# Gate panel ahead of the first mixing tile, sample rows in four parts, two weight panels scaled before the second norm

## The chip, the core and the metric

One Trainium2 chip, of which the kernel uses one core. The metric is the time of one execution on the device in microseconds (us), lower is better. The core has TensorE (PE, matmuls; PEld are its weight loads), VectorE (DVE), ScalarE (ACT), GpSimd (POOL) and SyncE (SP, which here issues the DMAs), each with a queue of its own that it works through in order; they wait for one another by semaphores.

## What is computed

One inference step of a two-layer decoder trunk in float32 for 512 prompt tokens and 32 sample tokens (8 sequences of 4), 544 columns in all, model width 1024. Layer 0 is a gated mixer, layer 1 stick-breaking attention over a shared K and V; behind each stands a gated embedding. The part that the change touches, shortened:

```python
def chunk_gmlp(xn, w_in, ln_g, ln_b, w_s, b_s, w_out):      # layer 0; xn = rms_norm(h)
    u, v, gate = jnp.split(xn @ w_in, 3, axis=-1)           # each 2048 wide
    v = layer_norm(v, ln_g, ln_b)                           # for the sample rows also an output
    s = jnp.einsum('gts,bnsgc->bntgc', causal(w_s), chunks(v)) + b_s   # 8 groups, chunks of 128
    return (u * s * jax.nn.silu(gate)) @ w_out, v

def per_layer_embed(h, p_i, w_ple_i, g_ple_i, w_gate_i):
    gate = jax.nn.sigmoid(rms_norm(h, g_ple_i) @ w_gate_i)
    return h + (p_i @ w_ple_i) * gate

# after layer 0:  k, v = split(rms_norm(h, g_kv) @ w_kv);  layer 1:  q, gate = split(rms_norm(h, g) @ w_in_b)
```

## The kernel before, in words

All activations lie transposed, features on the partitions, the 544 tokens along the free axis. The weights come as panels of 1024 x 128 through a ring of four slots (`raw`): SyncE loads a panel, ScalarE makes its high part (`w_hi`, L832), VectorE the rest (`w_lo`, L1605), and `gemm` on TensorE multiplies it in 48 matmuls (eight row blocks, three products of high and low parts, two halves of the tokens). Three panels are split ahead (`AHEAD`). A panel's result lies in one of two accumulators (`acc`), and a panel that takes an accumulator waits until VectorE has read the one before it there. The panels from `END_PL0` on (K, V, q and gate of the attention layer) are also multiplied by a gain before the split: `scale_next` on GpSimd, L678.

Layer 0 first computes the 16 value panels and turns them to token rows (`v_nat`), with the statistics of the LayerNorm. Then come 16 mixing tiles in two halves of eight. A tile has a u panel and a gate panel, 128 features each. In the order of TensorE: gemm u, `spatial` (L1273), gemm gate. `spatial` multiplies the normalised value rows of the tile (`vhat`, made by `normalise` on ScalarE, L910) with the mixing matrix. VectorE, in order: split a panel, evict u into `u_r` (L1797), prepare the bias `bs_ln` (L1801), evict the mixed values as `s_t` (L1806, L1808), split a panel, evict the gate into `g_r` (L1814), make the low part of the product (`lo_x`, L1631). ScalarE in `mix_tile`: two high parts, the Silu on `g_r` (L926), `normalise` for the next tile, the high part of the product (`act_hi`, L930). GpSimd in `mix`: `u_r` times `s_t` (L740), then times `g_r` into `s_t` (L743, semaphore `y_made`).

The normalised value rows of the sample tokens are an output, `v_out`, 32 x 2048: ScalarE makes it (L906) before `vhat` of tile 0; GpSimd multiplies it by the LayerNorm gain and adds the bias (L729, L731), in one instruction each, before it enters `mix`; SyncE stores it after the first half (L532). The gain and the bias rows (`lng_bc`, `lnb_bc`) lie in memory that the products of the tiles overwrite later.

The embedding of layer 0 (`embed`) runs over eight rows of h. For each row VectorE evicts the gate, splits a panel, makes `act_lo` of the row before, multiplies and adds to h (L1848, L1605, L1631, L1855, L1857); GpSimd adds the square of each row of h to a sum (`squares`: L709, L712) and scales the first three panels of the attention layer between the rows. The square of row 7 ends the sum. TensorE adds it over the partitions inside the first K panel (L1196), ScalarE and VectorE make the inverse root with a Newton step of three instructions (L1658 to L1660), and the first results of the attention layer are evicted with it (`kt_t`, L1932, which TensorE then turns, L1334). GpSimd scales the following panels in a loop behind the last square.

## Time and profile before

| | |
|---|---|
| median of three runs | 1089.46 us (1089.18 to 1092.33) |
| the profiled execution | 1088.64 us, span 1086.9 us |
| mean granted TensorE clock | 0.961 of full speed |
| TensorE busy | 1033.2 us, 95% |
| VectorE, ScalarE, GpSimd busy | 593.6 us, 431.5 us, 230.4 us |
| the chain that ended last | TensorE 90%, VectorE 5%, ScalarE 2% |

The span runs from the first to the last instruction; the profiled execution's own time is 1.7 us longer than it. The rows below carry times in us from the start of the span. A wait in brackets behind an instruction is the idle time of its engine before it, and what ended it. The granted clock of TensorE has two levels, 1.00 (2.4 GHz) and 0.50 (1.2 GHz); a value in between in a window means that both occurred in it.

### The profile page before, as it was taken

To read this page: it belongs to the slowest core of one execution; us is meant where nothing else is said; L and a number is where in the kernel's file an instruction comes from. 1 tells how busy PE (TensorE), PEld (TensorE's weight loads), DVE (VectorE), ACT (ScalarE), POOL (GpSimd) and SP (SyncE) were. 2 spreads that over 40 slices of the span, in tenths; PEclk is the share of its full clock that TensorE was granted. 3 is DMA by queue.
4 is the path that set the end of the run, shared out by engine and by line. 5 is a ranking of instruction groups with operands and counts; after the bars stand their busy time and mean duration, and the time that the engine had idled before them with its cause. 6 is when DMAs were issued, how large, how long until landed. Compare 5 with 4: busy or idle time off the path is not lost.

```text
span 1086.9 us, 20219 instructions
## 1 busy us (share of the span) xinstructions
PE 1033.2 (95%) x7960; PEld 950.8 (87%) x7960; DVE 593.6 (55%) x821; ACT 431.5 (40%) x654; POOL 230.4 (21%) x196
## 2 busy tenths in 40 slices
PE   6999989999999999999999999999968999899996
PEld 6889979999999999999888888888846766689996
DVE  6544454444334446665658887788773333256634
ACT  5111144443123333332256657766672322223411
POOL 2000042221022222525522222230001000014231
PEclk8999989999999999999999999999976899889998
DMA  9322212223222233322122222322145777603202
GB/s 258 98 78 78 77 40 77 77 77 107 83 86 80 80 90 89 94 79 78 58 78 59 83 73 81 90 60 77 39 175 214 257 271 276 214 21 98 59 1 83
DMA packets 148268, 111.28 MB, mean 102 GB/s; under 512 B 3971, under 2 KB 138259, under 8 KB 148115
## 3 DMA queue, kind: packets, MB, share of 16 engines
q1 hardware_dynamic: 148210, 110.49, 33.0%
q8 instruction: 39, 0.64, 0.2%
q14 instruction: 19, 0.15, 0.0%
HBM read 103.53 MB, written 6.95 MB: 102 GB/s over the span
## 4 chain that ended last, share of the span: by engine, by line
PE 90%; DVE 5%; ACT 2%; issue 1%; DMA 1%; POOL 0%; DVEq 0%; SPq 0%; ACTq 0%; POOLq 0%
PE acc L1154 65%; PE acc L1457 2%; PE ob_pair L1381 2%; PE ob_pair L1310 2%; PE zb_pair L1515 2%; PE zb_pair L1279 1%; PE ob_pair L1471 1%; PE acc L1367 1%; PE acc L1356 1%; PE zb_pair L1356 1%; PE zb_pair L1506 1%; PE zb_pair L1367 1%; PE zb_pair L1480 1%; PE zb_pair L1491 1%; DVE vt L1713 1%
## 5 line engine op out<-in xcount | busy, mean ns | idle before, releaser
L1154 PE MATMUL acc<-act_hi,w_hi 128*128 128x272 f32 x1904 | 404.1, 294 | 8.6 <-DVE act_lo L1634 4.2
L1154 PE MATMUL acc<-act_hi,w_lo 128*128 128x272 f32 x1904 | 394.8, 289 | 0.0
L1154 PE MATMUL acc<-act_lo,w_hi 128*128 128x272 f32 x1904 | 394.5, 289 | 0.0
L1154 PEld LDWEIGHTS acc<-act_hi,w_hi 128*128 128x128 f32 x1904 | 299.7, 189 | 14.1 <-issue 9.1
L1154 PEld LDWEIGHTS acc<-act_lo,w_hi 128*128 128x128 f32 x1904 | 300.8, 189 | 0.0
L1154 PEld LDWEIGHTS acc<-act_hi,w_lo 128*128 128x128 f32 x1904 | 299.0, 190 | 0.0
L832 ACT ACTIVATE w_hi<-raw 128x1024 fp32r<-128x1024 f32 x120 | 125.2, 1048 | 149.0 <-PE acc L1154 144.0
L1605 DVE TENSOR_TENSOR w_lo<-raw,w_hi 128x1024 fp32r<-128x1024 f32 x120 | 155.9, 1300 | 15.7 <-ACT w_hi L832 14.3
L678 POOL TENSOR_TENSOR raw<-raw,cols 128x1024 f32<-128x1024 f32 x32 | 67.8, 2121 | 155.7 <-DMA raw<-in_w_kv_dram 83.1
L1883 DVE TENSOR_TENSOR_SCAN absz<-relz,absz 128x128 f32<-128x128 f32 (+3 forms) x64 | 65.2, 1060 | 1.6 <-ACT absz L999 1.6
L740 POOL TENSOR_TENSOR u_r<-u_r,s_t 128x544 f32<-128x544 f32 x16 | 36.2, 2266 | 134.6 <-DVE s_t L1808 134.6
L1006 ACT ACTIVATE wts<-relz,bias 128x128 f32<-128x128 f32 (+3 forms) x64 | 32.5, 554 | 67.4 <-DVE relz L1885 67.3
L926 ACT ACTIVATE g_r<-g_r 128x544 f32<-128x544 f32 x16 | 10.5, 659 | 109.5 <-DVE g_r L1814 109.5
L1814 DVE TENSOR_TENSOR g_r<-acc,rinv 128x544 f32<-128x544 f32 x16 | 11.6, 724 | 56.6 <-PE acc L1154 56.6
L1641 DVE TENSOR_TENSOR h<-acc,h 128x544 f32 x24 | 17.4, 724 | 44.8 <-PE acc L1154 41.7
L709 POOL TENSOR_TENSOR sq_a<-h 128x544 f32<-128x544 f32 x21 | 23.0, 1094 | 86.1 <-DVE h L1857 61.6
L1713 DVE TENSOR_TENSOR vt<-acc,rinv 128x544 f32<-128x544 f32 x16 | 11.6, 724 | 53.4 <-PE acc L1154 53.4
L964 ACT ACTIVATE gate<-gate 128x544 f32<-128x544 f32 x16 | 10.6, 661 | 73.8 <-DVE gate L1848 73.8
L1457 PEld LDWEIGHTS acc<-ident,kpage 128*128 128x128 f32 x256 | 33.4, 161 | 7.1 <-issue 6.2
L1631 DVE TENSOR_TENSOR act_lo<-s_t,act_hi 128x544 f32 (+1 forms) x16 | 11.6, 725 | 51.0 <-ACT act_hi L930 51.0
L846 ACT ACTIVATE act_hi<-h,cols x16 | 12.0, 751 | 69.1 <-DVE h L1641 69.1
L1848 DVE TENSOR_TENSOR gate<-acc,rinv 128x544 f32<-128x544 f32 x16 | 11.6, 724 | 48.5 <-PE acc L1154 48.4
(249 smaller groups left out, 1260.9 us busy)
## 6 DMA issues: line engine op xcount, KB each, us to landing
raw<-in_w_in_a_dram SPq DMA_DIRECT2D x48, 512.0 KB, 4.1
kpage<-in_cache_k_dram SPq DMA_DIRECT2D x32, 512.0 KB, 5.9
vpage<-in_cache_v_dram SPq DMA_DIRECT2D x32, 512.0 KB, 5.4
raw<-in_w_out_a_dram SPq DMA_DIRECT2D x16, 512.0 KB, 3.9
raw<-in_w_ple_gate_dram SPq DMA_DIRECT2D x16, 512.0 KB, 3.8
raw<-in_w_kv_dram SPq DMA_DIRECT2D x16, 512.0 KB, 3.8
raw<-in_w_in_b_dram SPq DMA_DIRECT2D x16, 512.0 KB, 3.9
raw<-in_w_out_b_dram SPq DMA_DIRECT2D x8, 512.0 KB, 5.4
```

The costliest lines, as they stand in the source:

```text
L678: pool.tensor_tensor(raw[:, s, :, :], raw[:, s, :, :], gain[:, :, None].to_broadcast([P, KT, P]), ALU.mult).then_inc(raw_scaled, 1)
L709: pool.tensor_tensor(sq_scratch[0][:, :], hn, hn, ALU.mult).then_inc(sq_step, 1)
L740: pool.tensor_tensor(u_r[:, :], u_r[:, :], s_t[:, :], ALU.mult).then_inc(us_done, 1)
L832: nc.scalar.activation(w_hi[:, s, :, :], raw[:, s, :, :], ACT.Copy).then_inc(hi_made, 1)
L1006: nc.scalar.activation(wts[:, e, 0:w], relz[j % 2][:, e, 0:w], ACT.Exp, bias=bias_of(a, e))\
L1154: mm = pe.matmul(t[:, c, 0:TH], wt[:, s, kt, :], xt[:, kt, c * TH:(c + 1) * TH], start=start and kt == kts[0] and wt is w_hi and xt is xh, ...
L1310: mm = pe.matmul(t[:, c, 0:TH], wt[:, kt, cs], xt[:, kt, c * TH:(c + 1) * TH], start=kt == 0 and wt is wp_hi and xt is p_hi, stop=kt == PK ...
L1356: pe.matmul(z[:, e, 0:w], qt_t[r, par, j * P:(j + 1) * P], kt_t[r, par, 0:w], start=True, stop=False, skip_group_check=True)
L1457: mm = pe.transpose(t[:, m, g * P:(g + 1) * P], kpage[b % 2][:, g, (2 * two + m) * P:(2 * two + m + 1) * P], ident[:, :])
L1605: dve.tensor_tensor(w_lo[:, s, :, :], raw[:, s, :, :], w_hi[:, s, :, :].bitcast(F32), ALU.subtract)\
L1713: dve.tensor_tensor(halves(vt[:, k % 2, :]), both(t), halves(rinv[:, :]), ALU.mult)\
L1883: dve.tensor_tensor_scan(z, r, z, 0.0, ALU.add, ALU.add).then_inc(scanned, 1)
```

## The change

It does three things. In the first two mixing tiles, now written out ahead of the loop on TensorE and ScalarE, TensorE's order is gemm u0, gemm gate 0, spatial 0, gemm u1, spatial 1, gemm gate 1. The ScalarE instruction for `v_out` moves from before `vhat` of tile 0 to behind `vhat` of tile 1, inside tile 0. GpSimd treats the sample rows in four parts of 512 columns, one behind each of tiles 0 to 3 (also written out), and `lng_bc` gets a place that those tiles don't overwrite. And after the loop of `embed(0)`, before the square of row 7, GpSimd scales two more panels (`EARLY`), which the loop behind it then leaves out.

```diff
+EARLY = 2
@@ placement
         vt = place("vt", [P, 2, T], F32, at)
+        at = [x1_base + size([P, KT, T]) - size([NS, E_A])]
+        lng_bc = place("lng_bc", [NS, E_A], F32, at)
         ws_nat = place("ws_nat", [P, NG, P], F32, at)
         params = place("params", [N_COL, P], F32, at)
-        lng_bc = place("lng_bc", [NS, E_A], F32, at)
+        at = [at_x1[0] - size([NS, E_A])]
         lnb_bc = place("lnb_bc", [NS, E_A], F32, at)
@@ SyncE
-                    sp.wait_ge(vout_done, 1)
+                    sp.wait_ge(vout_done, 4)
@@ GpSimd
-            pool.wait_ge(vout_step, 1)
-            pool.tensor_tensor(v_out[:, :], v_out[:, :], lng_bc[:, :], ALU.mult).then_inc(vout_step, 1)
-            pool.wait_ge(vout_step, 2)
-            pool.tensor_tensor(v_out[:, :], v_out[:, :], lnb_bc[:, :], ALU.add).then_inc(vout_done, 1)
+            def sample_row(c):
+
+                cs = slice(c * (E_A // 4), (c + 1) * (E_A // 4))
+                if c == 0:
+                    pool.wait_ge(vout_step, 1)
+                pool.tensor_tensor(v_out[:, cs], v_out[:, cs], lng_bc[:, cs], ALU.mult).then_inc(vout_step, 1)
+                pool.wait_ge(vout_step, c + 2)
+                pool.tensor_tensor(v_out[:, cs], v_out[:, cs], lnb_bc[:, cs], ALU.add).then_inc(vout_done, 1)
+
                         pool.tensor_tensor(s_t[:, :], u_r[:, :], g_r[:, :], ALU.mult).then_inc(y_made, 1)
-
-                with repeat(pool, N_UG // SLOTS, (ytile, 2)):
+                        if peeled is not None:
+                            sample_row(peeled * 2 + k)
+
+                if hf == 0:
+                    turn(0)
+                    turn(1)
+                with repeat(pool, N_UG // SLOTS - (2 if hf == 0 else 0), (ytile, 2)):
                     turn()
@@ GpSimd, embed(layer), behind the loop over the rows
+                if layer == 0:
+                    for _ in range(EARLY):
+                        scale_next()
                 squares(KT - 1, True)
...
-            turns[0] = NP - 1
+            turns[0] = NP - 2
...
-            for _ in range(AHEAD + 1):
+            for _ in range(4 + AHEAD + 1 - EARLY):
                 scale_next()
@@ ScalarE
-            nc.scalar.activation(v_out[:, :], v_nat[0:NS, QB, :], ACT.Identity, bias=ln_s[0:NS, 3, QB:QB + 1],
-                                 scale=ln_s[0:NS, 2, QB:QB + 1]).then_inc(vout_step, 1)
...
                 if not last:
                     normalise(j + 1, 1 - k)
+                if first:
+                    nc.scalar.activation(v_out[:, :], v_nat[0:NS, QB, :], ACT.Identity, bias=ln_s[0:NS, 3, QB:QB + 1],
+                                         scale=ln_s[0:NS, 2, QB:QB + 1]).then_inc(vout_step, 1)
                 wait_apart(act, y_made, ytile.now())
...
+                if hf == 0:
+                    mix_tile(0, 0, 0, False, True)
+                    mix_tile(1, 1, 1)
+                with repeat(act, N_UG // SLOTS - 1, (panel, SLOTS), (ytile, 2), (accs, 4)) as i:
@@ TensorE
             for hf in range(HALF):
-                with repeat(pe, N_UG // SLOTS, (panel, SLOTS), (accs, 4), (ytile, 2)) as i:
+                if hf == 0:
+                    gemm(0)
+                    gemm(0)
+                    spatial(0, 0)
+                    gemm(0)
+                    spatial(1, 0)
+                    gemm(0)
+                with repeat(pe, N_UG // SLOTS - (1 if hf == 0 else 0), (panel, SLOTS), (accs, 4), (ytile, 2)) as i:
                     for k in range(2):
                         gemm(0)
-                        spatial(k, i + hf * (NG // 2))
+                        spatial(k, i + (1 if hf == 0 else NG // 2))
                         gemm(0)
```

## Rows read from the trace of the kernel before

**Rows 1.** Timeline, first tile: start us, us, engine, line, operation, count, [idle <-releaser].

```profile
143.97 0.16 DVE L1766 SCALAR_TENSOR_TENSOR ln_s<-mv,ln_s 128x5 f32<-128x5 f32 x1
144.16 2.09 ACT L906 ACTIVATE v_out<-v_nat,ln_s 32x2048 f32<-32x2048 f32 x1 [1.12 <-DVE ln_s L1766]
146.16 2.01 ACT L915 ACTIVATE vhat<-v_nat,ln_s 128x128 f32<-128x128 f32 x5
...
148.32 2.07 PE L1279 MATMUL zb_pair<-ws_t,vhat 128*128 x8 [4.40 <-ACT vhat L915]
...
150.92 5.44 POOL L731 TENSOR_TENSOR v_out<-v_out,lnb_bc 32x2048 f32<-32x2048 f32 x1
...
151.85 0.71 DVE L1797 TENSOR_TENSOR u_r<-acc,rinv 128x544 f32<-128x544 f32 x1
```

**Rows 2.** Windows: stretch, length, busy PE, PEld, DVE, ACT, POOL, clock, DMA, GB/s.

```profile
148.00:149.00 1.00, 0.68 (x3) 0.69 (x4) 0.00 (x0) 0.98 (x2) 1.00 (x1) 0.50 0.00 0
```

**Rows 3.** Chain that ended last: start, us, work; ten panels in a row.

```profile
246.13 60.34 PE acc L1154 x480
```

**Rows 4.** Timeline of TensorE: spatial matmuls of tiles 1 and 2.

```profile
163.99 1.05 PE L1279 MATMUL zb_pair<-ws_t,vhat 128*128 x8
...
177.45 1.05 PE L1279 MATMUL zb_pair<-ws_t,vhat 128*128 x8
```

**Rows 5.** Windows of the weight splits alone (L1605): DVE busy (count), clock, DMA.

```profile
0.00:137.00 137.00, 22.88 (x19) 0.98 0.42 117
```

**Rows 6.** Timeline, tile 0: first `s_t` instruction, and `vhat` of tile 1.

```profile
156.80 0.25 DVE L1806 SCALAR_TENSOR_TENSOR s_t<-ob_pair,cols,bs_ln 128x32 f32<-128x32 f32 x1 [0.26 <-DVE bs_ln L1801]
...
160.07 2.02 ACT L915 ACTIVATE vhat<-v_nat,ln_s 128x128 f32 x5
```

**Rows 7.** Timeline of GpSimd in tile 1 and VectorE in tile 3.

```profile
167.00 2.27 POOL L740 TENSOR_TENSOR u_r<-u_r,s_t 128x544 f32<-128x544 f32 x1 [5.34 <-DVE s_t L1808]
...
198.55 0.72 DVE L1814 TENSOR_TENSOR g_r<-acc,rinv 128x544 f32<-128x544 f32 x1 [4.07 <-PE acc L1154]
```

**Rows 8.** Timeline of the norm behind layer 0's embedding: GpSimd, VectorE, TensorE.

```profile
515.70 1.35 POOL L712 TENSOR_TENSOR sumsq<-sumsq,sq_a 128x544 f32<-128x544 f32 x1
...
518.34 1.21 DVE L1605 TENSOR_TENSOR w_lo<-raw,w_hi 128x1024 fp32r<-128x1024 f32 x1
519.69 0.73 DVE L1631 TENSOR_TENSOR act_lo<-h,act_hi 128x544 fp32r<-128x544 f32 x1
...
521.09 0.72 DVE L1857 TENSOR_TENSOR h<-h,gate 128x544 f32<-128x544 f32 x1
...
524.73 8.43 POOL L678 TENSOR_TENSOR raw<-raw,cols 128x1024 f32<-128x1024 f32 x4
...
524.83 1.18 PE L1196 MATMUL zb_pair<-sumsq,ones 128*128 128x272 f32 x4 [0.41 <-POOL sumsq L712]
534.65 0.66 PE L1334 MATMUL ob_pair<-ident,kt_t 128*128 128x128 f32 x4 [1.87 <-DVE kt_t L1932]
```

**Rows 9.** Timeline of SyncE: loads of the panels that follow.

```profile
504.89 7.93 SPq L477 DMA_DIRECT2D raw<-in_w_kv_dram  x2
```

**Rows 10.** Timeline two embedding rows earlier: a scale and the split issued beside it.

```profile
501.89 1.90 POOL L678 TENSOR_TENSOR raw<-raw,cols 128x1024 f32<-128x1024 f32 x1
...
503.30 1.56 DVE L1605 TENSOR_TENSOR w_lo<-raw,w_hi 128x1024 fp32r<-128x1024 f32 x1
```

**Rows 11.** One line, the second Newton instruction: ns shortest/median/longest of its three.

```profile
L1659 DVE SCALAR_TENSOR_TENSOR sumsq<-sumsq,ms x3: 724/726/2303, 466.7 to 1016.4; 128x544 f32<-128x544 f32 x3
```

**Rows 12.** Windows behind the wait for `kt_t`; columns as in rows 2.

```profile
535.00:536.00 1.00, 1.00 (x8) 1.00 (x7) 1.00 (x3) 0.00 (x0) 0.00 (x0) 0.67 0.00 0
...
538.00:539.00 1.00, 1.00 (x7) 1.00 (x7) 0.19 (x1) 0.00 (x0) 0.00 (x0) 0.62 0.96 281
```

**Rows 13.** Timeline of TensorE in the attention layer's last step.

```profile
800.31 0.44 PE L1367 MATMUL zb_pair<-ident,wts 128*128 128x128 f32 x2 [2.98 <-ACT wts L1006]
```

**Rows 14.** Window of TensorE there: stretch, length, busy, clock, DMA, GB/s.

```profile
800.00:801.00 1.00, 0.44 (x2) 1.00 0.56 221
```

More of the change, by code:

```diff
@@ L725, in _, with turn @@
                 .then_inc(bs_ready, 1)
-            pool.wait_ge(vout_step, 1)
-            pool.tensor_tensor(v_out[:, :], v_out[:, :], lng_bc[:, :], ALU.mult).then_inc(vout_step, 1)
-            pool.wait_ge(vout_step, 2)
-            pool.tensor_tensor(v_out[:, :], v_out[:, :], lnb_bc[:, :], ALU.add).then_inc(vout_done, 1)
             ytile = Count()
+            def sample_row(c):
[5 more added lines that the diff above has]
+                pool.tensor_tensor(v_out[:, cs], v_out[:, cs], lnb_bc[:, cs], ALU.add).then_inc(vout_done, 1)
             def mix(hf):
-                def turn():
+                def turn(peeled=None):
                     for k in range(2):
@@ L914, in normalise, with mix_tile @@
                     n = P if t < QB else NS
-                    ins = nc.scalar.activation(vhat[0:n, k, t, :], v_nat[0:n, t, bass.ds(j * P, P)], ACT.Identity,
+                    cs = slice(j * P, (j + 1) * P) if isinstance(j, int) else bass.ds(j * P, P)
+                    ins = nc.scalar.activation(vhat[0:n, k, t, :], v_nat[0:n, t, cs], ACT.Identity,
                                                bias=ln_s[0:n, 3, t:t + 1], scale=ln_s[0:n, 2, t:t + 1])
                 ins.then_inc(vh_made, 1)
-            def mix_tile(j, jy, k, last=False):
+            def mix_tile(j, jy, k, last=False, first=False):
                 ytile.step()
@@ L928, in mix_tile @@
                     normalise(j + 1, 1 - k)
+                if first:
+                    nc.scalar.activation(v_out[:, :], v_nat[0:NS, QB, :], ACT.Identity, bias=ln_s[0:NS, 3, QB:QB + 1],
+                                         scale=ln_s[0:NS, 2, QB:QB + 1]).then_inc(vout_step, 1)
                 wait_apart(act, y_made, ytile.now())
-                nc.scalar.activation(act_hi[1][:, bass.ds(jy, 1), :].rearrange("p a t -> p (a t)"), s_t[:, :],
+                nc.scalar.activation(act_hi[1][:, sl(jy), :].rearrange("p a t -> p (a t)"), s_t[:, :],
                                      ACT.Copy).then_inc(x_hi, 1)
@@ L935, in _ @@
             for hf in range(HALF):
-                turns = N_UG // SLOTS - (1 if hf == HALF - 1 else 0)
-                with repeat(act, turns, (panel, SLOTS), (ytile, 2), (accs, 4)) as i:
+                if hf == 0:
+                    mix_tile(0, 0, 0, False, True)
+                    mix_tile(1, 1, 1)
+                with repeat(act, N_UG // SLOTS - 1, (panel, SLOTS), (ytile, 2), (accs, 4)) as i:
                     for k in range(2):
-                        mix_tile(i * 2 + (hf * KT + k), i * 2 + k, k)
+                        if hf == 0:
+                            mix_tile(i * 2 + (2 + k), i * 2 + (2 + k), k)
+                        else:
+                            mix_tile(i * 2 + (hf * KT + k), i * 2 + k, k)
                 if hf == HALF - 1:
@@ L1276, in spatial @@
                 pe.wait_ge(vh_made, ytile.now())
-                gs = bass.ds(g, 1)
+                gs = sl(g)
                 for c in range(QB):
@@ L1285, in _ @@
             for hf in range(HALF):
-                with repeat(pe, N_UG // SLOTS, (panel, SLOTS), (accs, 4), (ytile, 2)) as i:
+                if hf == 0:
+                    gemm(0)
[5 more added lines that the diff above has]
+                with repeat(pe, N_UG // SLOTS - (1 if hf == 0 else 0), (panel, SLOTS), (accs, 4), (ytile, 2)) as i:
                     for k in range(2):
                         gemm(0)
-                        spatial(k, i + hf * (NG // 2))
+                        spatial(k, i + (1 if hf == 0 else NG // 2))
                         gemm(0)
```

## The prediction, on record before the changed kernel ran

> **What bounds the kernel now.** I read the page first: TensorE is busy in nearly every one of its 40 slices, so a change to another engine pays only where TensorE stands still or runs at its lower clock. Then the list of waits, for where it stands, and the timeline and the windows around the two places that the diff touches. The first is the step from the value panels to the first mixing tile. TensorE ends the first u panel and then idles 4.40 us until `vhat` of tile 0 is there [rows 1]; in that stretch the granted clock goes to 0.50 of full speed, 1.2 GHz instead of 2.4, and it is still there when work resumes [rows 2]. The second is the norm between layer 0 and the attention layer: a short wait for the sum of squares, a longer one for `kt_t`, and behind that again a spell at half clock (rows below).
>
> **First tile: what TensorE gains.** At full clock a panel costs 60.34 / 10 = 6.03 us (480 matmuls are ten panels [rows 3]), and a tile 177.45 - 163.99 = 13.46 us, which leaves 13.46 - 2 x 6.03 = 1.40 us for its spatial matmuls [rows 4]. Now u0 ends at 148.32 - 4.40 = 143.92 and the spatial matmuls of tile 1 start at 163.99 [rows 1, 4]; between lie g0, spatial 0 and u1, worth 6.03 + 1.40 + 6.03 = 13.46. So 163.99 - 143.92 - 13.46 = 6.6 us are lost: 4.4 standing, 2.2 at half clock. With the gate panel ahead, g0 can start at 143.92. Its weights must be split by then: 19 panels are split before 137 us [rows 5], that is the 16 value panels and u0, g0, u1, so both it and u1 are ready. Its accumulator is the one that the last transposed value tile left. Spatial 0 comes at 143.92 + 6.03 = 149.95.
>
> **Is `vhat` there?** The `v_out` activation stands between the LayerNorm scalars and `vhat`; moving it starts `vhat` at 144.16 instead of 146.16, so it ends near 146.2 [rows 1], 3.8 us before TensorE asks. No wait, no reason for the clock to fall.
>
> **What comes late next.** (a) u1 needs the accumulator of u0, freed by the `u_r` eviction, which on VectorE stands behind a weight split that waits for ScalarE. Everything on ScalarE behind `v_out` moves up by 2.0 us, so the eviction moves from 151.85-152.56 to about 149.85-150.6 [rows 1]; u1 wants it at 149.95 + 1.40 = 151.35. Slack 0.8. (b) Spatial 1 needs `vhat` of tile 1, which stands behind the Silu of g0. From the first `s_t` instruction to the end of that `vhat` took 156.80 to 162.09, 5.29 us with nothing waited for in between [rows 6]. In the new order `s_t` can start some 0.2 us after spatial 0, at 151.55, so `vhat` 1 ends at 156.84; TensorE wants it at 151.35 + 6.03 = 157.38. Slack 0.5: thin, but positive. The value I take is the whole 6.6 us; the lower end, by the same rows, is about 2 us less, if a second table load (ScalarE) or a held VectorE instruction gets into chain (b) and the stall is moved to spatial 1 instead of removed. A gain above 6.6 has no source here beyond 0.2 us of overlap between panels.
>
> **The sample's rows in four parts.** The two GpSimd instructions took up to 5.44 us each [rows 1]; a quarter of each is at most 1.4 us, a pair at most 2.7, behind the last GpSimd instruction of tiles 0 to 3. Queued behind them on GpSimd is the next tile's first product, before which GpSimd idles 5.34 us [rows 7]; on ScalarE `v_out` (2.09 us) now stands before `act_hi` of tile 0. They may also hold VectorE (next part): in tile 0 `act_lo` starts near 159.5, a hold of 2.7 us, the split and the eviction of u1 put its end near 163.5, and u2 asks for that accumulator at 157.38 + 1.40 + 6.03 = 164.8. In later tiles VectorE idles 4.07 us before `g_r` [rows 7]. Cost nothing; if the cover failed in all four tiles, 4 x 2.7 us. The store of the rows waits for four marks instead of one, long before SyncE gets there. The new places of `lng_bc` and the others in memory cost no time.
>
> **Two panels scaled early: GpSimd and VectorE exclude each other.** After the square of row 6 (ends 517.05 [rows 8]) GpSimd now scales two panels, 1.90 us each, before it waits for row 7. Their weights are there: the second load is issued at 504.89 [rows 9], and the second norm finds all four that it scales without a gap between them [rows 8]. In the trace a VectorE instruction on two SBUF operands doesn't run beside such a scale: one issued at 503.30 ended at 504.86, 1.07 after the scale that ended at 503.79 [rows 10], and a Newton step that takes 0.73 alone took 2.30 beside the scales [rows 11]. So the split issued at 518.34 is held by the first scale (to 518.95) and ends at 520.0 instead of 519.55; the second scale takes its turn behind it and ends near 521.8; the `act_lo` that follows the split is held until then and ends near 522.35 instead of 520.4; the last row of h, done at 521.81 before [rows 8], is done near 523.8. TensorE's wait for the sum grows from 0.41 to about 2.4 us [rows 8]. On the other side the four scales that ran through the Newton steps from 524.73 to 533.16 [rows 8] are two: they end near 530.5, the first Newton step is held by the second of them, the other two run in 0.73 each, and `kt_t` comes near 533.4, before TensorE (now near 534.7) asks. The wait of 1.87 [rows 8] is gone and 1.96 has been added in front: even. The Trainium skill ("SBUF — State Buffer", section "Who interferes with whom") speaks against this part: it says that whoever of the two issues first keeps the shared port pair for the whole instruction. By that rule the held split and `act_lo` would need their full times behind the scales, and h would be done 0.4 us later still; the rows, in which part of a held instruction is done when its turn comes, decide for 1.96.
>
> **The clock at the norm.** Behind the stall of 1.87 the clock was at half from about 535.3 to 538.8 [rows 12], 3.4 us, in which a little over half of the work was done: 1.5 lost. A stall of 2.4 us one panel earlier most likely costs the same. But length alone doesn't settle it: behind a stall of 2.98 us the clock was still full [rows 13, 14]. Bounds of the whole part: no hold at all, both stall and slow spell gone, -1.87 - 1.5 = -3.4; both VectorE instructions held for both scales, h 3.8 us late, +1.8 with the slow spell in its place. I take 0, nearest to the rows of the hold.
>
> **Sum.** -6.6 + 0 = -6.6 on the profiled execution of 1088.64: 1082.0. The median of the runs shown is 1089.46, 0.8 above that execution, and gives 1082.9. I say 1082.5.
>
> **Rivals.**
> 1. The stall at the sum doesn't drop the clock: 1.5 us less, 1081.0. For: [rows 13, 14]; against: [rows 2, 12]. 0.22.
> 2. The early scales hold nothing that matters: 3.4 less, 1079.1. For: GpSimd stands idle from 517.05 until h is done at 521.81 [rows 8]; against: [rows 10, 11]. 0.12.
> 3. The change doesn't do what it says: the wait turns up again at spatial 1, chain (b), 1 to 2 us and perhaps a slow spell of 1.5: 1083.5 to 1086. For: slack of 0.5; against: a chain without waits in [rows 6]. 0.10.
> 4. Slower than before: the quarter rows hold VectorE in the four tiles, and each hold reaches TensorE through the accumulators. Price 4 x 2.7 = 10.9, less 6.6: 1093.8. It decides from the point where a hold is longer than what VectorE has over in a tile, 4.07 us [rows 7], or 1.3 in tile 0. Against: a hold is 2.7 at most, and VectorE takes its turn between the two row instructions, as it does between scales [rows 8]. 0.03.
>
> **How the numbers follow.** Forecast 0.50, rivals 0.22, 0.12, 0.10, 0.03, and 0.03 for what I don't see. The range 1078.8 to 1085.5 takes in rivals 1 and 2 and most of 3. About 0.3%, 3.3 us, can be told from no change; faster than 1086.2 are the forecast, rivals 1 and 2 and nearly all of 3: 0.92 faster, 0.05 within, 0.03 slower.
>
> **What would show it.** Right: spatial 0 starts without a wait about 6 us after u0, the clock is full from there to tile 2, and the spatial matmuls of tile 1 lie about 13.5 us behind the end of u0. At the norm: a split and an `act_lo` stretched beside two scales, the wait for the sum near 2.4 us, none for `kt_t`, Newton steps of 0.73. Wrong: a wait for `vhat` at spatial 1, waits for `u_r` or `g_r` in tiles 0 to 3, or a sum that waits 0.4 as before.

## The result

| | before | after |
|---|---|---|
| median | 1089.32 us, 4 runs (1085.08 to 1092.33) | 1076.47 us, 4 runs (1076.27 to 1077.06) |
| ratio after to before, estimated from all runs | | 0.9886, 95% interval 0.9852 to 0.9919 |
| profiled execution | 1088.64 us, span 1086.9 us | 1076.27 us, span 1074.5 us |
| granted clock over the span | 0.961 | 0.972 |

The kernel gained 12.85 us in the median. 7.0 had been forecast (1082.5 from 1089.46, with 1078.8 as the lower end of the range), so the sign was right and the size wrong. The two profiled executions differ by nearly the same, 12.4 us of span. The timelines of TensorE, laid beside each other, show where. The offset is the start in after less the start in before:

| TensorE comes to | before | after | offset | gained on the way |
|---|---|---|---|---|
| first broadcast of `diag` | 24.36 | 24.88 | +0.52 | -0.5 |
| spatial matmuls of tile 1 | 163.99 | 157.83 | -6.16 | 6.7 |
| the same of tile 15 | 400.54 | 394.37 | -6.17 | 0.0 |
| sum of the second norm | 524.83 | 520.58 | -4.25 | -1.9 |
| transposes of `kt_t` | 534.65 | 528.37 | -6.28 | 2.0 |
| first transposes of V | 542.69 | 534.83 | -7.86 | 1.6 |
| last transposes of V | 784.30 | 776.45 | -7.85 | 0.0 |
| transposes of the output, behind the sample's attention | 1071.21 | 1058.84 | -12.37 | 4.5 |

**First tile.** Timeline of after around it, with the line numbers of the changed kernel; the spatial matmuls of tile 0 compare with [rows 1], those of tile 1 with [rows 4]:

```profile
144.70 2.04 ACT L930 ACTIVATE vhat<-v_nat,ln_s 128x128 f32<-128x128 f32 x5 [1.12 <-DVE ln_s L1796]
...
148.86 0.72 DVE L1827 TENSOR_TENSOR u_r<-acc,rinv 128x544 f32<-128x544 f32 x1
...
150.38 1.05 PE L1302 MATMUL zb_pair<-ws_t,vhat 128*128 128x128 f32 x8
...
155.21 2.02 ACT L930 ACTIVATE vhat<-v_nat,ln_s 128x128 f32<-128x128 f32 x5
...
157.14 2.08 ACT L945 ACTIVATE v_out<-v_nat,ln_s 32x2048 f32<-32x2048 f32 x1
157.83 1.05 PE L1302 MATMUL zb_pair<-ws_t,vhat 128*128 128x128 f32 x8
...
159.29 1.29 POOL L738 TENSOR_TENSOR v_out<-v_out,lng_bc 32x512 f32<-32x512 f32 x1 [2.49 <-ACT v_out L945]
...
160.66 1.65 POOL L740 TENSOR_TENSOR v_out<-v_out,lnb_bc 32x512 f32<-32x512 f32 x1
161.10 2.30 DVE L1635 TENSOR_TENSOR w_lo<-raw,w_hi 128x1024 fp32r<-128x1024 f32 x1
163.32 0.71 DVE L1827 TENSOR_TENSOR u_r<-acc,rinv 128x544 f32<-128x544 f32 x1
```

Neither spatial row carries a bracket, where before had `[4.40 <-ACT vhat L915]`. `vhat` of tile 1 ends at 157.23, 0.6 before TensorE comes to it. The last four rows are a quarter of the sample's rows at work: a weight split that overlaps the GpSimd pair takes 2.30 instead of 1.21 [rows 8], and nobody on TensorE waits for it. The windows (length, busy PE, PEld, DVE, ACT, POOL with counts, granted clock, DMA, GB/s) are full and at full clock, where before had 0.50 [rows 2]:

```profile
143.00:148.00 5.00, 5.00 (x43) 5.00 (x42) 1.50 (x10) 3.51 (x8) 0.00 (x0) 1.00 0.00 0
148.00:153.00 5.00, 5.00 (x41) 4.84 (x40) 2.93 (x6) 1.92 (x2) 0.07 (x1) 1.00 0.36 105
```

**The norm.** Timeline of after, to be compared with [rows 8]:

```profile
510.87 4.73 POOL L681 TENSOR_TENSOR raw<-raw,cols 128x1024 f32<-128x1024 f32 x2
...
512.17 1.68 DVE L1635 TENSOR_TENSOR w_lo<-raw,w_hi 128x1024 fp32r<-128x1024 f32 x1
513.77 2.41 DVE L1661 TENSOR_TENSOR act_lo<-h,act_hi 128x544 fp32r<-128x544 f32 x1
...
516.86 0.73 DVE L1887 TENSOR_TENSOR h<-h,gate 128x544 f32<-128x544 f32 x1
...
520.48 3.75 POOL L681 TENSOR_TENSOR raw<-raw,cols 128x1024 f32<-128x1024 f32 x2
520.58 1.18 PE L1219 MATMUL zb_pair<-sumsq,ones 128*128 128x272 f32 x4 [2.32 <-POOL sumsq L715]
...
524.85 0.73 DVE L1689 SCALAR_TENSOR_TENSOR sumsq<-sumsq,ms 128x544 f32<-128x544 f32 x1
...
528.37 0.60 PE L1364 MATMUL ob_pair<-ident,kt_t 128*128 128x128 f32 x4
```

The sum is now waited for 2.32 us (0.41 before), `kt_t` not at all (1.87 before): the wait has changed places. But behind it the clock is full, where before it had fallen [rows 12]:

```profile
528.00:530.00 2.00, 2.00 (x19) 2.00 (x18) 1.76 (x4) 1.06 (x1) 0.00 (x0) 1.00 0.13 39
530.00:532.00 2.00, 2.00 (x18) 2.00 (x18) 1.12 (x2) 0.00 (x0) 0.00 (x0) 1.00 0.85 245
```

**The rest.** 4.5 us are gained behind the last transposes of V, where the change edits nothing and the five costliest entries in the list of waits of TensorE are the same within 0.2 us. What differs there is where TensorE runs at half clock. Most of the experiments went to this.

### The profile page after: what moved, and what is told of

Read it like the earlier page. It is cut to its first block, busy times and chain, and to the rows that moved or that the text cites. A ratio compares the mean times of both kernels' runs of the same rounds, so it can differ in the third digit from the quotient of the medians.

```text
span 1074.5 us, 20176 instructions
## 1 busy us (share of the span) xinstructions
PE 1023.1 (95%) x7960; PEld 941.9 (88%) x7960; DVE 597.6 (56%) x821; ACT 422.0 (39%) x647; POOL 231.2 (22%) x202
## 4 chain that ended last, share of the span: by engine, by line
PE 91%; DVE 5%; ACT 2%; issue 1%; DMA 1%; POOL 0%; DVEq 0%; SPq 0%; ACTq 0%; POOLq 0%
PE acc L1177 67%; PE ob_pair L1340 2%; PE ob_pair L1411 2%; PE acc L1487 2%; PE zb_pair L1545 2%; PE zb_pair L1302 1%; PE ob_pair L1501 1%; PE acc L1397 1%; PE acc L1386 1%; PE zb_pair L1386 1%; PE zb_pair L1536 1%; PE zb_pair L1397 1%; PE zb_pair L1510 1%; PE zb_pair L1521 1%; DVE vt L1743 1%
## 5 line engine op out<-in xcount | busy, mean ns | idle before, releaser
L1635 DVE TENSOR_TENSOR w_lo<-raw,w_hi 128x1024 fp32r<-128x1024 f32 x120 | 158.1, 1318 | 7.8 <-ACT w_hi L848 6.4
L1913 DVE TENSOR_TENSOR_SCAN absz<-relz,absz 128x128 f32<-128x128 f32 (+3 forms) x64 | 70.1, 1136 | 2.1 <-ACT absz L1022 2.1
L1664 DVE SCALAR_TENSOR_TENSOR act_lo<-h,cols,act_hi (+1 forms) x24 | 28.9, 1224 | 19.7 <-ACT act_hi L862 19.7
```

The source lines that it names most:

```text
L1635: dve.tensor_tensor(w_lo[:, s, :, :], raw[:, s, :, :], w_hi[:, s, :, :].bitcast(F32), ALU.subtract)\
L1664: dve.scalar_tensor_tensor(one(act_lo[into]), one(h), gain[:, sl(n)], one(act_hi[into]).bitcast(F32), ALU.mult, ALU.subtract).then_inc(x_l ...
L1913: dve.tensor_tensor_scan(z, r, z, 0.0, ALU.add, ALU.add).then_inc(scanned, 1)
```

## Experiments

Medians and ratios go by each experiment's own runs of the kernel before (17 to 26 of them, medians 1089.08, 1088.55, 1086.81 and 1087.2 in the four sets, each set on a chip of its own); a ratio is estimated from all runs and needn't be the quotient of two medians. Since the kernel before alone spreads from 1083.3 to 1092.4, the profiled execution's offsets carry more than the medians.

**First tile alone.** The changed kernel without the early scales.

```diff
-EARLY = 2
+EARLY = 0
```

> The changed kernel without the two early scales: only the first tile and the sample rows. By the account of the prediction spatial 0 and 1 start without a wait and every later panel comes 6.6 us earlier than in the kernel before; the norm waits as before, 0.4 us for the sum and 1.9 us for kt_t. The 4.5 us that the changed kernel gained beyond that in the sample's attention are put down to where the low spells of TensorE's clock fall there; by that theory this kernel's runs lie 6.6 us below those of before, give or take some 4 us, and its time goes with the granted clock of the run. The rival theory is that the 4.5 us belong to one part of the change: then they are here in full (11 us less than before) or not at all (6.6 less), in every run.

1081.54 us (7 runs, 1076.51 to 1082.63), ratio 0.9938, interval 0.9918 to 0.9958. The first tile gains 6.7 from the same start as in after (+0.60 to -6.10). Nothing else changes until `kt_t`, which waits 1.87 us as before; but in this trace the clock does not fall behind that wait, so 1.5 us are gained there without any early scale. The profiled run, 1076.51, was the best of the seven and gained 4.5 in the last stage; the other six lie between 1081.1 and 1082.6. That is 12.6 us below the kernel before in one run and 6.5 to 8.0 in six, so the rival, which wanted all runs alike, fell.

**Early scales alone**, on the kernel before:

```diff
+                if layer == 0:
+                    for _ in range(EARLY):
+                        scale_next()
                 squares(KT - 1, True)
...
-            for _ in range(AHEAD + 1):
+            for _ in range(4 + AHEAD + 1 - EARLY):
                 scale_next()
```

> The kernel before with the two early scales alone. The first tile stays as it was, with 4.4 us of waiting for vhat. At the norm the sum waits 2.3 us instead of 0.4, kt_t isn't waited for; if the clock falls behind that wait the panels after it come at the same time as before, if not 1.5 us earlier. By the theory of the clock's low spells the total is 0 to 1.5 us below before, give or take 4; by the rival, that the extra 4.5 us of the changed kernel come with the early scales, it is 6 us below in every run.

1085.67 us (12 runs), ratio 0.9972, interval 0.995 to 0.9994. The runs fall into two groups, six from 1081.7 to 1083.2 at a granted clock of .969 and six from 1088.1 to 1091.2 at .962 to .966. So here too the rival, 6 us less in every run, fell. The trace (1088.31) shows +1.9 at the sum and -2.0 at `kt_t`, no fall of the clock, and only 0.4 us gained behind the last V.

**Gate order alone.** Only TensorE's order is changed; `v_out` stays ahead of `vhat` and the sample's rows stay whole.

```diff
+                if hf == 0:
+                    gemm(0)
+                    gemm(0)
+                    spatial(0, 0)
+                    gemm(0)
+                    spatial(1, 0)
+                    gemm(0)
...
```

> The kernel before with TensorE's new order alone: v_out stays ahead of vhat on ScalarE and the sample rows stay two long GpSimd instructions. vhat of tile 0 ends near 148.2, still before TensorE asks (149.95). But the long rows run until 156.4 and hold the two-operand weight split in front of the gate eviction, so vhat of tile 1 comes near 161 and spatial 1 waits 3 to 4 us: the gain up to there is about 3 us instead of 6.6, less if the clock falls. The rival, that the rows in four parts do nothing for the time because GpSimd is off the path, gives the full 6.6 and no wait at spatial 1.

1086.72 us (12 runs), ratio 0.9994, interval 0.9975 to 1.0012. The wait at spatial 0 is gone and two others stand in its place. Timeline of this kernel, four engines:

```profile
148.83 1.28 ACT L832 ACT_TABLE_LOAD   x1
...
151.64 5.42 POOL L731 TENSOR_TENSOR v_out<-v_out,lnb_bc 32x2048 f32<-32x2048 f32 x1
...
153.20 4.05 DVE L1808 SCALAR_TENSOR_TENSOR bs_ln<-row_sum,cols,bs_bc 128x160 f32 x1
...
153.43 0.49 PE L1154 MATMUL acc<-act_hi,w_hi 128*128 128x272 f32 x2 [1.57 <-DVE u_r L1804]
...
162.84 1.16 PE L1279 MATMUL zb_pair<-ws_t,vhat 128*128 128x128 f32 x8 [1.64 <-ACT vhat L915]
```

`bs_ln`, 0.37 us in after, takes 4.05 beside the whole row of GpSimd. With it the chain `s_t`, `g_r`, Silu, `vhat` comes 5.6 us later than in after (`s_t` at 157.50 instead of 151.94): 3.7 of that are the hold, the rest `v_out` and a ScalarE table load that still stand ahead. At tile 2 the offset is +0.49 with the start at +0.56: the first tile gains nothing. The two waits cost 3.2 us, and the clock falls behind each of them for 3.4 us, which costs 1.7 and 1.6 more. That the whole rows spoil the gain was expected and held. But spatial 1 waited 1.64 instead of 3 to 4 us, the wait for `u_r` was not foreseen, and the long row held `bs_ln` and not the split.

**The rest of the first tile alone.** The changed kernel with the old order on TensorE; `v_out` behind `vhat`, the rows in four parts and the early scales stay.

```diff
-                if hf == 0:
-                    gemm(0)
-                    gemm(0)
-                    spatial(0, 0)
-                    gemm(0)
-                    spatial(1, 0)
-                    gemm(0)
...
```

> The changed kernel with the old order on TensorE (u, gate, spatial): v_out behind vhat, the sample's rows in four parts and the early scales stay. Mine: vhat is 2.0 us sooner, so the wait before spatial 0 shrinks from 4.40 to about 2.4 us; a shorter stall either keeps the half clock behind it (spatial 1 is 2.0 earlier than before) or not (4.2 earlier). The rows in four parts cost nothing: from spatial 1 on, the offset stays the same until the norm. At the norm about 1.7 us as in the other two kernels with early scales. Rival: the gate order carries the whole 6.6 us and moving v_out gives nothing (the gate order alone gave nothing either): offset of spatial 1 within 0.5 of before. A second rival: the quarter rows hold VectorE in tiles 0 to 3: the offset worsens by over 0.5 from spatial 1 to spatial 4. Time 1080 to 1087 by the draw of the clock.

1085.39 us (12 runs, 1079.62 to 1088.77), ratio 0.9967, interval 0.9946 to 0.9987. TensorE's row:

```profile
147.98 1.43 PE L1302 MATMUL zb_pair<-ws_t,vhat 128*128 x8 [2.43 <-ACT vhat L930]
```

The wait shrinks from 4.40 to 2.43, as expected of `vhat` two us sooner. From the start (+1.58) to tile 2 (-0.98) 2.6 us are gained. From tile 1 to tile 3 the offset stays (-0.96 and -0.99), so the quarters cost nothing. The two halves of the first tile give 0.1 and 2.6 us, together 6.7. The two waits of the gate order alone say why: the gate panel can only cover `vhat` once ScalarE's work comes early enough and nothing long holds VectorE behind it. What of this belongs to the place of `v_out`, what to the four parts, and what to the table loads that go with the tiles written out on ScalarE (below), no run parts.

**One early scale instead of two.**

```diff
-EARLY = 2
+EARLY = 1
```

> The changed kernel with one panel scaled early instead of two, three beside the Newton steps. By the hold that the two scales cost (sum wait 0.41 to 2.3, that is 0.95 each), the sum waits about 0.9 to 1.3 us; three scales end near 531 on the clock of the kernel before, the third Newton step is no longer held and kt_t is waited for 0 to 0.6 us. The first panel of the attention layer starts 0.5 to 1.3 us earlier against the start of the kernel than with two. Rival: the two waits are not a sum of holds; kt_t waits over 1 us and the first panel is no earlier than with two. Time: within 1.5 us of the changed kernel in runs of the same granted clock.

1077.12 us (6 runs, 1073.81 to 1079.66), ratio 0.9898, interval 0.9872 to 0.9924. Timeline of VectorE and TensorE:

```profile
512.45 1.68 DVE L1635 TENSOR_TENSOR w_lo<-raw,w_hi 128x1024 fp32r<-128x1024 f32 x1
514.05 0.71 DVE L1661 TENSOR_TENSOR act_lo<-h,act_hi 128x544 fp32r<-128x544 f32 x1
...
519.17 1.18 PE L1219 MATMUL zb_pair<-sumsq,ones 128*128 128x272 f32 x4 [0.64 <-POOL sumsq L715]
...
527.42 0.66 PE L1364 MATMUL ob_pair<-ident,kt_t 128*128 128x128 f32 x4 [0.30 <-DVE kt_t L1962]
```

The split is stretched as in after (1.68), `act_lo` isn't (0.71 instead of 2.41). So it is the second scale that costs the sum its wait, and the 0.95 for each that I had expected was the wrong division: the first costs 0.2, the second 1.7. The wait for `kt_t` lies within the 0 to 0.6 us expected. From tile 15 to the first V panel this kernel gains 2.9 us (-5.87 to -8.76), after 1.7.

**Two scales one row sooner**, ahead of the square of row 6.

```diff
                     scale_next()
+                    if layer == 0 and n == KT - 1:
+                        for _ in range(EARLY):
+                            scale_next()
                 if n > 0:
                     squares(n - 1, True)
-        if layer == 0:
-            for _ in range(EARLY):
-                scale_next()
```

> The changed kernel with the two early scales put ahead of the square of row 6 instead of behind it, so that they run beside the VectorE work of the row before the last and the last row of h is free of them. If the holds of the prediction are the cause of the longer wait for the sum, that wait goes back to about 0.4 us, kt_t still isn't waited for, and the attention layer's third panel comes about 1.9 us earlier than in the changed kernel: 1074.5. If the holds aren't the cause, the wait stays near 2.3 and the time at 1076.5.

1077.67 us (6 runs, 1076.76 to 1081.57), ratio 0.9908, interval 0.9886 to 0.9931. The sum waits 1.32 us instead of 2.32, and the same stretch gains 2.7 us. Neither 0.4 nor 2.3 us, the two values expected, came: the holds moved to the row before, whose h then came late, and the `act_lo` ahead of the last row of h was held once more (1.66 us instead of 0.71). Neither this kernel nor the one above is faster than the changed kernel in the median: what they gain ahead of 784 us they lose behind it.

**The changed kernel again, and the early scales again.** Nothing is edited; the question is whether the last 4.5 us belong to the kernel or to the run.

> The changed kernel once more, with nothing edited. Two theories on the 4.5 us that are gained behind the attention layer's panels, where the change touches nothing. (H) They are a draw of TensorE's clock in the last attention step and the sample's attention, which falls anew in each run: then the changed kernel too has runs near 1081 to 1082 at a granted clock of .964 to .966, as the kernel with the first tile alone had (six of its seven runs), beside those at 1076.5 and .972, and its median over many runs lies at 1077 to 1081. (R) They belong to the two parts together: then all runs lie within 1 us of 1076.5 at .972, as the first four did.

> The kernel before with the early scales alone, once more: its times fell in two groups, 1081.7 to 1083.2 at a granted clock of .969 and 1088.1 to 1091.2 at .962 to .966, and the traced run was of the upper one. (H) The two groups come again, and where the traced run is of the lower one, its trace agrees with the first up to the attention layer's panels (about 784 us) within 0.5 us and gains the 5 to 6 us behind it, step by step across spells of half clock, with no wait changed by more than 0.3 us there. (R) The lower group differs before 784 us, for instance at the first tile or the norm: then the draw sits at the places that the change touches.

The changed kernel: 1075.56 us (6 runs: five from 1074.41 to 1077.09 at .970 to .974, one at 1083.99 and .964), ratio 0.9901, interval 0.9869 to 0.9933. Neither theory was right in full: the median lies below the 1077 to 1081 of the one, and one run of six is the slow one that the other excluded. The early scales alone: 1082.78 us (12 runs, nine of them from 1081.4 to 1083.4), ratio 0.9973, interval 0.9951 to 0.9996, and this time the profiled run was of the lower group. The same kernel has now been traced in both. With their starts set equal, the two traces never part by more than 0.25 us up to the last V panel, and agree there to 0.02 (offsets +1.48 to +0.21 in the one, +0.54 to -0.75 in the other). Behind it they part by 4.2 us (286.5 and 282.4 to the transposes of the output), a little less than the 5 to 6 of the expectation. Windows counted from the last transposes of V on, first the run of 1088.31, then the run of 1083.35; the clock is the third number from the end:

```profile
799.51:829.51 30.00, 19.86 (x130) 14.39 (x130) 19.64 (x27) 14.94 (x25) 2.87 (x11) 0.72 0.36 125
829.51:859.51 30.00, 26.82 (x175) 19.83 (x173) 11.04 (x15) 9.81 (x16) 2.31 (x10) 0.83 0.77 283
859.51:889.51 30.00, 28.88 (x220) 20.37 (x222) 9.20 (x14) 8.06 (x14) 1.53 (x8) 0.94 0.78 290
889.51:934.51 45.00, 43.32 (x338) 29.04 (x338) 13.80 (x21) 12.47 (x22) 2.30 (x12) 0.96 0.73 257
```

```profile
798.55:828.55 30.00, 19.84 (x135) 13.65 (x139) 20.56 (x28) 15.29 (x26) 3.27 (x12) 0.72 0.37 130
828.55:858.55 30.00, 27.52 (x194) 19.49 (x186) 9.96 (x13) 9.75 (x17) 1.95 (x8) 0.89 0.82 302
858.55:888.55 30.00, 28.88 (x225) 19.62 (x217) 9.20 (x14) 8.06 (x14) 2.19 (x12) 0.94 0.83 294
888.55:933.55 45.00, 42.83 (x345) 29.19 (x344) 15.62 (x25) 12.68 (x22) 1.68 (x9) 1.00 0.74 262
```

The second run gets 194 matmuls done in the second stretch where the first gets 175, for a clock of 0.89 against 0.83. The changed kernel's own windows are those of the second run almost number for number; the kernel before has a third pattern, slower still in the first stretch. After first:

```profile
821.45:851.45 30.00, 27.51 (x194) 19.49 (x186) 9.96 (x13) 9.72 (x17) 1.95 (x8) 0.89 0.81 300
...
881.45:926.45 45.00, 42.84 (x345) 29.22 (x345) 15.62 (x25) 12.67 (x22) 1.69 (x9) 1.00 0.75 260
```

```profile
799.30:829.30 30.00, 21.83 (x126) 15.45 (x127) 19.47 (x27) 14.94 (x25) 2.86 (x10) 0.60 0.34 119
829.30:859.30 30.00, 26.88 (x179) 20.03 (x176) 11.08 (x15) 9.81 (x16) 2.31 (x10) 0.83 0.77 280
```

So the 4.5 us are no property of the two kernels: one kernel can have either.

**Dummy work ahead of the stage.** In every trace I now read, in windows of 0.1 us, at what moment behind the last transposes of V the clock first falls, and how long TensorE then takes to the transposes of the output. To move the moment without touching the stage, 128x128 matmuls whose result nobody reads go between the halves of layer 0. Eight of them shifted what follows by 1.71 us, so one is 0.214; the other sizes below are given as their traces show them.

```diff
                         gemm(1, KT * (1 + hf) if k == 0 else None)
+                if hf == 0:
+                    for _ in range(8):
+                        pe.matmul(ob_pair[:, 0, 300:428], ident[:, :], ones[:, :], start=True, stop=True)
```

Eight in the kernel before, eleven in the changed one:

> The kernel before with eight 128x128 matmuls added between the halves of layer 0, whose result nobody reads: about 2.0 us more work for TensorE (0.25 each by the four of the rinv broadcast). In ten traces so far the last attention step with the sample's attention (from the last V panel to the transposes of the output) took 282.1 to 282.4 us where the clock's first fall came 15.8 to 16.25 us behind the start of that panel, and 283.9 to 286.9 where it came 16.6 to 18.1 us behind it; and all falls and rises of one trace keep step with its first fall, near 14 us. (H) So it is the moment at which the stage begins, against that step, that decides, and work that delays the stage by 2 us moves the kernel before towards the good moment: that stage 282 to 283 in more than half of the runs, median 1085.5 to 1087.5 in spite of the added work. (R) The clock's spells are a matter of chance, or belong to what the change removed: the added work costs its 2 us, median 1090.5 to 1091.

> The changed kernel with eleven such matmuls added between the halves of layer 0, about 2.7 us. (H) The moment at which the last attention step begins decides its length: 2.7 us move the changed kernel out of the good moment, the stage takes 284.5 to 287 instead of 282.2 to 282.4, and the kernel 1081 to 1084, that is 5 to 7 us more for 2.7 us of work. (R) The good spells come from the change itself: the work costs its 2.7 us, 1078.5 to 1079.2, and the stage stays at 282.4.

Both expectations missed: 1089.12 (12 runs, ratio 1.0008, interval 0.9991 to 1.0026), where one theory wanted under 1087.5 and the other 1090.5 or more; and 1080.52 (6 runs, five of them 1080.04 to 1081.88, ratio 0.9927, interval 0.99 to 0.9955) for 2.36 us of work, where the one wanted 1081 or more and the other 1079.2 or less. A single threshold between a good and a bad moment is too simple. Four more runs with other amounts of work:

> The changed kernel with four dummy matmuls between the halves of layer 0. Eleven of them shifted all that follows by 2.36 us and eight by 1.71, so each costs 0.214 and four 0.86 us. With eleven, the time less the added work was 1078.2 in the median, against 1075.6 to 1076.5 without any. (Chance) Time less added work lies at 1075.5 to 1076.5 in the median here and at every size. (Moment) It differs between the sizes by over 2 us, with most runs of a size near its median; the start of the kernel varies by 1.6 us against the first fall of the clock, so a small shift of 0.86 should still find most runs in the good case: 1076.5 to 1077.5 in all.

> Seven of them, 1.50 us. (Chance) 1077.1 to 1078.0 in the median. (Moment) Between the good case without any and the 1080.5 with eleven: 1078 to 1081, of which 0.5 to 3 us are not the added work but the stage behind 784 us, over 283 us long in the trace.

> Sixteen, 3.43 us. (Chance) 1079.0 to 1080.0 in the median, and more than with eleven by 1.1 less whatever was unlucky there. (Moment) The shift past a bad moment can reach a good one again: time less added work then comes back to 1076 to 1077, that is 1079.2 to 1080.5 in all, no more than with eleven although 1.1 us more work was added, and the stage takes 282 to 283 us.

> The kernel before with four, 0.86 us. (Chance) The kernel before of the same chip plus 0.9. (Moment) Away from that by over 1 us to either side; eight of them (1.71 us) had given plus 2.3 on their chip.

| kernel, work added | runs | median | median less the work | spread |
|---|---|---|---|---|
| changed, none (both sets) | 10 | 1076.4 | 1076.4 | nine 1074.4 to 1077.1, one 1084.0 |
| changed, 0.89 | 11 | 1082.88 | 1082.0 | five 1076.5 to 1078.1, six 1082.9 to 1086.0 |
| changed, 1.46 | 6 | 1078.64 | 1077.2 | four 1078.4 to 1078.8, two 1083.9 and 1085.2 |
| changed, 2.36 | 6 | 1080.52 | 1078.2 | five 1080.0 to 1081.9, one 1084.9 |
| changed, 3.58 | 10 | 1080.40 | 1076.8 | nine 1079.4 to 1081.8, one 1086.5 |
| before, 0.81 | 12 | 1090.21 | 1089.4 | two 1082.3 and 1082.5, ten 1086.3 to 1092.2 |

Each row falls into two groups, and its median only tells which is the larger. With 0.89 us of work five runs of eleven are in the lower one, with none nine of ten, with 3.58 us nine of ten, with 1.46 us four of six. Equal odds at all sizes are unlikely by this but not excluded: a difference as large as that between nine of ten and five of eleven comes by chance in some 6 cases of 100. Nor did all rows run on one chip: those with 0.89, 1.46 and 3.58 us of work did, that with 2.36 us and the second set without any on two others. So what the medians of this table differ by is not shown to come from the amount of work. The traces say more. All sixteen, by the moment of the first fall:

| first fall behind the last V, us | stage, us | traces |
|---|---|---|
| 14.94 | 281.2 | before + 0.81 |
| 15.80 to 15.81 | 282.1 to 282.2 | after again, rows without gate order, after + 3.58 |
| 16.14 to 16.25 | 282.4 | after, first tile alone, early scales again, after + 0.89 |
| 16.40 | 289.0 | after + 2.36 |
| 16.63 to 16.74 | 286.5 | early scales alone, gate order alone, after + 1.46 |
| 17.28 | 286.9 | before |
| 17.43 | 283.9 | two scales one row sooner |
| 17.78 | 287.0 | before + 1.71 |
| 18.05 | 284.5 | one early scale |

Traces whose first fall agrees within 0.1 us agree in the length of the stage within 0.1 us, whatever kernel they are of; a fall 0.15 us later, 16.40 instead of 16.25, goes with 6.6 us more in the one trace that there is of it. My reading is that the stage is full of short waits and each spell at half clock moves the next; that such a small shift can do so much is seen, how it does is not shown. The changed kernel with 1.46 us added, traced at 16.66, shows the windows of the early scales' slower run number for number (same clock, matmuls within two):

```profile
825.16:855.16 30.00, 26.80 (x175) 19.85 (x173) 11.00 (x15) 9.81 (x16) 2.32 (x10) 0.83 0.79 284
855.16:885.16 30.00, 28.89 (x220) 20.40 (x223) 9.20 (x14) 8.05 (x14) 1.53 (x8) 0.94 0.79 296
885.16:930.16 45.00, 43.31 (x338) 29.04 (x338) 13.79 (x21) 12.47 (x22) 2.31 (x12) 0.96 0.70 252
```

The moment differs from run to run because the first broadcast of `diag` starts 9.65 to 11.38 us behind the run's very first fall of the clock (sixteen traces), and from kernel to kernel because whatever is shortened ahead of the stage lets it begin sooner. The Trainium skill ("TensorE: Matmul & The Clock Gate", section "What's actually happening") says that what gates the clock runs free and isn't reset when a kernel starts; a start that shifts by 1.7 us against the clock's first fall from trace to trace agrees.

**What the clock at the norm is worth** can be read from the same traces. From tile 15 to the first transposes of V, by whether the clock fell behind the norm:

| early scales | clock fell | stayed full |
|---|---|---|
| none | 0.0 (before) | -1.5 (first tile alone, gate order alone, before + 1.71, before + 0.81) |
| two | -0.1 (after + 0.89, after + 1.46) | -1.7 (after twice, early scales alone twice, rows without gate order, after + 3.58, after + 2.36) |

The windows of the changed kernel with 0.89 us added show it falling there:

```profile
520.00:522.00 2.00, 1.18 (x5) 0.98 (x5) 0.00 (x0) 0.00 (x0) 2.00 (x2) 0.85 0.00 0
522.00:524.00 2.00, 2.00 (x10) 1.88 (x9) 0.58 (x2) 1.45 (x4) 2.00 (x2) 0.50 0.00 0
```

Down each column, two early scales are worth 0.1 to 0.2 us. Along each row, the clock is worth 1.5 to 1.6, and it falls or stays with either kind of stall.

## Why the prediction was wrong, by its steps

**What bounds the kernel: right.** What the change removes lies at the two places named, nearly all of it at the first.

**First tile, 6.6: right**, 6.7 measured. The standing time and the half clock behind it are both gone, u1 found its weights and its accumulator, and both slacks held: `u_r` of tile 0 ends at 149.58, 2.2 before the end of spatial 0 lets u1 start (0.8 predicted), and `vhat` of tile 1 ends 0.6 before spatial 1 (0.5 predicted). The larger slack has a source that the prediction didn't count. In before a table load of ScalarE (an instruction of its own, `ACT_TABLE_LOAD`) stood between `vhat` and the next high parts:

```profile
148.19 1.28 ACT L832 ACT_TABLE_LOAD   x1
```

In after the high parts follow `vhat` at once. Its trace has 25 table loads, that of before 32; it is 25 in the kernels with the first two tiles written out on ScalarE (first tile alone and the rest of it alone among them) and 32 in those without (gate order alone, early scales alone). In the gate order alone the load is still there, and the wait of 1.57 us for `u_r` is little longer than it. Rival 3 did not occur. The gate order alone shows that the danger it described was real, but with the whole rows, not with the quarters.

**Rows in four parts, nothing: right in the sum, short in a duration.** The second GpSimd instruction of the quarter took 1.65, not 1.4, since VectorE's turns lie in it, and `act_lo` and the split behind it were held to 1.25 and 2.30. The predicted cover (u2's accumulator, wanted 1.3 us later) was enough: spatial 2 comes 13.46 us behind spatial 1. Rival 4 did not occur.

**Early scales, even: right, and close.** 0.15 us by the table above. The wait for the sum came to 2.32 (2.4 predicted), that for `kt_t` to none, and the second and third Newton steps to 0.73 and 0.72; the instructions named were the ones that were held. The wait for the sum grew by 1.91, and the prediction's 1.96 came from the rows. By the rule of the Trainium skill ("SBUF — State Buffer", section "Who interferes with whom") it would, by the prediction's estimate, have grown 0.4 more; this trace doesn't bear that out. Rival 2 fell: the scales hold `act_lo` for 1.7 us.

**The clock at the norm, 0: this step failed.** It took the spell at half clock as the price of a stall of about two us, to be paid again. In the profiled execution the clock did not fall, as in rival 1, and that is worth 1.5 to 1.6 us less time. But rival 1 was not right for its reason either: a stall of 1.87 us at an unchanged norm keeps full clock in four of five traces, and a stall of 2.3 loses it in two of nine. The row that the prediction built on, the spell of before, was one draw and the rarer one. The row that rival 1 leaned on was misread: the window behind the stall of 2.98 us [rows 14] ends 0.7 us after TensorE was at work again, and the clock fell 0.6 us later, at 801.58, when TensorE already stood still once more. Window of before, all engines:

```profile
801.50:802.00 0.50, 0.00 (x0) 0.00 (x0) 0.50 (x3) 0.50 (x2) 0.00 (x0) 0.58 1.05 393
```

So that row is no case of a stall that leaves the clock alone. At the norm, too, the three falls came 0.6 to 1.0 us after the work had begun again. What decides between fall and full clock there stays open. (A slip without weight: the upper bound of this part, 3.8 - 1.87, is 1.9 and not 1.8.)

**The sum, made against one profiled execution: this step failed, and was the larger.** It added -6.6 + 0 to one execution and so carried every stage that the change doesn't touch over unchanged, a term put at nothing without a reason. The last attention step and the sample's attention took 286.9 us in that trace and 282.4 in after, with the same work, and between 281.2 and 289.0 over sixteen traces. The three stated runs of before, 1089.18 to 1092.33, hid it; 23 runs of the next set went from 1083.29 to 1091.23. So 6.7 + 0.15 = 6.85 us are what the change removes; the forecast had 6.6. The other 5.5 of the 12.4 are 1.55 at the norm and 4.5 at the end, which is where the half clock fell in the two executions, less 0.5 by which the profiled execution of after started later. That part is a draw of the executions and nothing that the change removes: the trace of before with 0.81 us of work, 1082.27 us, had the short stage (281.2) and full clock at the norm; less that work the changed kernel's median is only 5 us below it.

Still, the gain of 12 us is no accident of four runs: nine of ten runs of the changed kernel lie within 1074.4 to 1077.1. A kernel that reaches its last stage 8 us sooner meets the clock at another moment, and the good one came more often. How often it would on another day, and why the first tile alone met it once in seven runs although its trace comes to that stage within 0.3 us of the changed kernel's, the runs don't settle. The two ran on different chips, and no run parts the chip from the kernel.

## What to carry to other kernels

Before a gain of one per cent is forecast from a profile, ask how far the stages that the change doesn't touch vary from run to run: here the granted clock of each run (.960 to .974) went with 8 us, more than the change itself removed. Shifting a stage that is full of short waits is a change of its own, by several us and of either sign, so that edits are better compared stage by stage in traces than by medians. And two edits around one stall can be worth little singly (0.1 and 2.6 us) and all of it together (6.7).

## What the runs showed of the hardware

- The clock's fall is not decided by the length of a stall alone. At the norm it fell behind a wait of 1.87 us in one trace of five and behind 2.3 us in two of nine; in the kernel with the gate order alone it fell behind both waits, of 1.57 and 1.64 us (half clock from 154.6 and from 164.8). In these five cases the fall came 0.6 to 2.0 us after TensorE had gone back to work, so a window that ends at once behind a stall doesn't show it.
- One scale on GpSimd stretched the VectorE split beside it by 0.5 us; a second scale right behind it held the next VectorE instruction for 1.7. To TensorE's wait for the sum the first added 0.2 us (0.41 to 0.64), the second 1.7 (to 2.32).
- A VectorE instruction of 0.37 us (`bs_ln`) took 4.05 beside a GpSimd instruction of 5.42 us. Cut into quarters, the same work held nothing in tiles 0 to 3 longer than 1.1 us (the split, 2.12 to 2.30 instead of 1.21).
- One stage with the same code took 281.2 to 289.0 us over sixteen traces, and traces in which the clock first fell at the same moment of it, within 0.1 us, agreed in its length within 0.1 us, whatever kernel they were of.
